# S5 rotations on VectorE over two buffers, and another order of projections, sums and roots in the mixer

**Profile.** One profiled execution on the slowest core, in us unless ns is written; L12 is line 12 of the kernel. 1 busy time (PEld: TensorE's weight loads), 2 busy tenths in 40 slices (PEclk: granted clock), 3 DMA queues, 4 the chain that ended last, 5 costly groups with the idle time before them and its releaser, 6 DMA issues.

```text
span 982.5 us, 18691 instructions; the slowest of 8 cores (980.0 to 982.5 us)
## 1 busy us (share of the span) xinstructions
PE 862.8 (88%) x6752; PEld 487.1 (50%) x6752; DVE 520.9 (53%) x885; ACT 480.0 (49%) x852; POOL 79.2 (8%) x149
## 2 busy tenths in 40 slices
PE   0466888889898988956999999999999999999997
PEld 0354656466665646533544444444444444444465
DVE  5777788898888889877133213221233203312123
ACT  5777776777767686454544512531145212421223
POOL 3002111202111110200004000000000000000000
PEclk9986989999898999977999999999999999999999
DMA  8727365465555645595839913110211102200121
GB/s 262 255 81 123 112 142 136 81 166 102 130 98 136 133 101 123 80 273 184 254 119 187 206 43 107 43 65 1 85 66 44 44 1 93 79 1 1 43 87 66
DMA packets 43485, 106.93 MB, mean 109 GB/s; under 512 B 5089, under 2 KB 18546, under 8 KB 42242
## 3 DMA queue, kind: packets, MB, share of 16 engines
q1 hardware_dynamic: 28562, 83.18, 25.9%
q0 software_dynamic: 14112, 19.93, 14.6%
q10 hardware_dynamic: 720, 2.62, 0.9%
HBM read 102.94 MB, written 34.23 MB: 140 GB/s over the span
## 4 chain that ended last, share of the span: by engine, by line
PE 71%; DVE 12%; ACT 9%; issue 5%; DMA 2%; DVEq 0%; SPq 0%; ACTq 0%
PE bankA L918 16%; PE bankV L918 16%; PE pairW L974 9%; PE pairO L974 8%; PE bankA L659 6%; PE pairO L905 3%; DVE tp L1682 2%; DMA wst<-w_in 2%; PE bankA L672 2%; PE pairW L905 2%; PE bankV L659 2%; DVE X L1686 2%; PE pairW L885 2%; DVE tq L1684 1%; DVE tq L1683 1%
## 5 line engine op out<-in xcount | busy, mean ns | idle before, releaser
L1778 DVE TENSOR_TENSOR actT<-sgt,bankV 128x512 bf16<-128x512 f32 (+1 forms) x110 | 66.3, 606 | 239.5 <-PE bankV L918 157.6
L1314 ACT ACTIVATE sgt<-bankA 128x512 f32<-128x512 f32 (+1 forms) x110 | 58.6, 533 | 166.4 <-PE bankA L918 156.4
L918 PE MATMUL bankA<-h2T,wgA 128*128 128x512 bf16 (+1 forms) x440 | 89.9, 347 | 0.2 <-ACT sgt L1314 0.2
L918 PE MATMUL bankV<-h2T,wuA 128*128 128x512 bf16 (+1 forms) x440 | 89.9, 347 | 0.2 <-DVE actT L1778 0.2
L918 PE MATMUL bankA<-h2T,wgB 128*128 128x512 bf16 (+1 forms) x440 | 89.9, 347 | 0.0
L918 PE MATMUL bankV<-h2T,wuB 128*128 128x512 bf16 (+1 forms) x440 | 89.9, 347 | 0.0
L659 PE MATMUL bankA<-hT,win 128*128 128x256 bf16 (+3 forms) x648 | 80.9, 285 | 6.7 <-ACT vb L1101 5.5
L659 PEld LDWEIGHTS bankA<-hT,win 128*128 128x128 bf16 (+1 forms) x648 | 63.3, 104 | 19.2 <-issue 8.9
L1793 DVE SCALAR_TENSOR_TENSOR ot<-pairW,fst,gpf_row 128x1024 f32<-128x1024 f32 x8 | 10.3, 1283 | 96.9 <-ACT fst L1370 96.9
L918 PEld LDWEIGHTS bankV<-h2T,wuA 128*128 128x128 bf16 x440 | 39.8, 98 | 41.8 <-issue 0.3
L918 PEld LDWEIGHTS bankV<-h2T,wuB 128*128 128x128 bf16 x440 | 39.8, 98 | 41.6
(11 more groups left out here) (314 smaller groups left out, 1484.8 us busy)
## 6 DMA issues: line engine op xcount, KB each, us to landing
x_scratch<-xf SPq DMA_DIRECT2D x17, 512.0 KB, 4.2
x1o<-x_scratch SPq DMA_DIRECT2D x17, 512.0 KB, 4.3
wst<-w_in SPq DMA_DIRECT2D x8, 1032.0 KB, 8.7
xt<-xp SPq DMA_DIRECT2D x16, 512.0 KB, 6.4
xf<-xp SPq DMA_DIRECT2D x16, 512.0 KB, 6.4
yp<-ot SPq DMA_DIRECT2D x16, 512.0 KB, 2.9
x1r<-x_scratch SPq DMA_DIRECT2D x13, 512.0 KB, 4.9
wg_bf<-w_gate POOLq DMA_DIRECT2D x32, 176.0 KB, 3.8
```

Source lines behind the costliest of these rows:

```text
L918: ins = mm(bk[:, 0:ng], lhsT=wt[half][:, kt, c0:c0 + 128], rhs=h2T[:, kt, 0:ng], start=kt == 0, stop=kt == 7)
L1314: actv(sgt[ff % 2][:, 0:ng], bank("a", "gate", gi, ff)[:, 0:ng], AF.Silu).then_inc(*T.up("act_ffn", ("free", "gate", gi, ff), ("sgt", gi, ...
L1778: tt(actT[:, ff, 0:ng], sgt[ff % 2][:, 0:ng], bank("v", "up", gi, ff)[:, 0:ng], ALU.mult).then_inc(*T.up("dve_ffn", ("free", "up", gi, ff) ...
```

**Starting point.**

- median of 3 runs: 984.21 us (983.51 to 985.07)
- profiled execution: 984.01 us
- its span, slowest core: 982.5 us (all cores 980.0 to 982.5)
- granted TensorE clock of that core: 0.953
- TensorE busy: 862.8 us, 88%
- VectorE busy: 520.9 us, 53%
- ScalarE busy: 480.0 us, 49%
- GpSimd busy: 79.2 us, 8%

**Reference program.**

```python
h = rms_norm(x, g_pre_mix)
q, k, v, g, gk_lr, u = split(h @ w_in)        # 256, 256, 512, 512, 16, 512 columns
# gated linear attention, 4 heads, chunks of 64 tokens
b = cumsum(log_sigmoid(gk_lr @ w_gk2 + b_gk) / 16)
att = tril((q * exp(b)) @ (k * exp(-b)).T)
o = att @ v + (q * exp(b)) @ S
S = exp(b_last) * S + (k * exp(b_last - b)).T @ v
o = rms_norm(o, gla_norm) * silu(g)
# S5: diagonal complex state h, 32 groups x 64 states
h_t = abar * h_{t-1} + B u_t
y = gelu(Re(C h) + D u)
y = rms_norm(y * sigmoid(y @ w_s5_glu), s5_norm)
x = x + rms_norm(concat(o, y) @ w_o, g_post_mix)
x = x + rms_norm((silu(h2 @ w_gate) * (h2 @ w_up)) @ w_down, g_post_ffn)   # h2 = rms_norm(x, g_pre_ffn)
```

**Change tried.** In both rotations of MIDS the additions are taken apart from the products. The four tiles alternate between two buffers (tq and what was tp), the other product is written straight to X (in the second rotation multiplied in place), and the addition of one tile is placed behind products of the next; explicit events between the steps stand in for the wait at the end of each tile. The number and the size of VectorE's instructions stay the same. Beside it the `yield` numbers move: on TensorE the q projection ahead of the S5 sum, the k projection between that sum and the sums of GLA squares (ssum), and the v projections between the two output products (F); on ScalarE the second copy of u, the squares and the roots of the S5 norm earlier, and the copies of v; on VectorE the GLU product, the scaling into mixs, and the residual addition apart from the product ahead of it. Two of GpSimd's conversions wait for the g projections where they waited for v.

```diff
--- before.py
+++ after.py
...
     spt, cb, ebt, enbt, qd, ki_t, kend_t, vb, sg = [r2[k] for k in ("spt", "cb", "ebt", "enbt", "qd", "ki", "kend", "vb", "sg")]
     X5, tp, tq, attT, kendT, Sgb, osq, rs, hT = [r2[k] for k in ("X5", "tp", "tq", "attT", "kendT", "Sgb", "osq", "rs", "hT")]
     eend = spt
+    tqs = [tq, tp]
     par_t = r2["params_sb"]
     Bre, Bim, Cre, Cim = [resh(par_t[:, 256 * i:256 * i + 256], [16, 16]) for i in range(4)]
     are, aim, ldt = [par_t[:, 1024 + 16 * i:1040 + 16 * i] for i in range(3)]
...
                 yield (32, 36)[ti]
                 g.wait_ge(*T.at("full", "F", blocks[i - 1].f0 + ti))
                 convert()
-            for ti in range(2):
-                yield (39, 41)[ti]
-                g.wait_ge(*T.at("full", "kv", i + 1, ti))
+            for par in range(2):
+                yield (39, 41)[par]
+                g.wait_ge(*T.at("full", "g", i + 1, par))
                 convert()
             if i == 1:
                 yield 43
...
             full(ins, "kl", b.idx)
             yield 24
             uproj(1)
-            yield 28
+            yield 27
             bk = take("v", "q", b.idx)
             fm(bk, 0, 128, 0)
             full(fm(bk, 128, 128, BT), "q", b.idx)
-            yield 30
+            yield 27.6
             bk = take("v", "k", b.idx)
             fm(bk, 256, 128, 0)
             full(fm(bk, 384, 128, BT), "k", b.idx)
-            yield 38
+            yield 33
             vproj(0)
-            yield 40
+            yield 34
             vproj(1)
             for par in range(2):
                 yield (43, 45)[par]
...
                                      rhs=qd[64 * par:64 * par + 64, pr, 64 * c:64 * c + 64], start=False, stop=c == 3,
                                      skip_group_check=True)
                 full(ins, "o", b.idx)
-            yield 27.2
+            yield 27.2 if b.first else 28
             ssum(b)
 
         def MIDS(b):
...
             sp = spt[:, 0:2 * ntb]
             seq("act_front", actv(sp, bank("a", "kl", b.idx)[:, 0:2 * ntb], AF.Exp, scale=-1.0), ("free", "kl", b.idx))
             actv(sp, sp, AF.Ln, bias=1.0).then_inc(*T.up("act_front", ("spt", b.idx)))
-            yield 26.5
+            yield 26.5 if b.idx <= 1 else 24.8
             uev(1)
             yield 29
             c = cb[:, 0:2 * ntb]
...
                 actv(ebl[:, :, 0:4], c3[:, :, 63:BT:64], AF.Exp, scale=-1.0 / 16).then_inc(*T.up("act_front", ("ebl", b.idx)))
             a.wait_ge(*T.at("dl", b.idx))
             actv(eend[:, 0:2 * ntb], sp, AF.Exp, scale=1.0 / 16).then_inc(*T.up("act_front", ("eend", b.idx), ("kend_exp", b.idx)))
+            yield 37
+            vev(0)
             yield 39.5
-            vev(0)
-            yield 42.5
             vev(1)
             yield 46
             if b.idx >= 1:
...
             actv(tz[:, :, 0:nt], W, AF.Tanh, scale=0.5).then_inc(*T.up("act_back", ("free", "glu", b.idx), ("gtanh2", b.idx)))
             if b.idx < LAST:
                 seq("act_back", actv(warm, one_t, AF.Ln))
-            yield 27
+            yield 24.5 if b.idx < LAST else 27
             a.wait_ge(*T.at("gv2", b.idx))
             if not b.first:
                 a.wait_ge(*T.at("full", "s5", b.idx - 1))
                 T.after(a, "act_back")
             actv(sqb[:, :, 0:nt], gv[:, :, 0:nt], AF.Square).then_inc(*T.up("act_back", ("sqb", b.idx)))
-            yield 28.5 if b.idx < LAST else 29
+            yield 26.5 if b.idx < LAST else 29
             a.wait_ge(*T.at("full", "s5", b.idx))
             if not b.first:
                 a.wait_ge(*T.at("mixs", b.idx - 1))
...
             X, nx = Xv(b), b.ncx
             C_, S_, R_ = tabs(b)
             x0 = 0 if b.first else 1
+            cols = slice(x0, x0 + nx)
+
+            def xin(ft):
+                rr = slice(4 * ft, 4 * ft + 4)
+                return rr, X[:, :, rr, cols].rearrange("p i r c -> p r i c"), tqs[ft % 2][:, :, :, 0:nx]
+
+            def products(ft):
+                rr, Xr, tq_ = xin(ft)
+                v.wait_ge(*T.at("full", "C", b.idx, ft))
+                bk = bank("v", "C", b.idx, ft).rearrange("p (r i c) -> p r i c", r=4, i=2)[:, :, :, 0:nx]
+                tt(Xr, bk, C_[:, rr, cols].unsqueeze(2).to_broadcast([128, 4, 2, nx]), ALU.mult).then_inc(*T.up("dve_s5"))
+                if ft >= 2:
+                    v.wait_ge(*T.at("xadd", b.idx, ft - 2))
+                tt(tq_[:, :, 0, :], bk[:, :, 1, :], S_[:, rr, cols], ALU.mult).then_inc(*T.up("dve_s5"))
+                stt(tq_[:, :, 1, :], bk[:, :, 0, :], -1.0, S_[:, rr, cols], ALU.mult, ALU.mult).then_inc(
+                    *T.up("dve_s5", ("free", "C", b.idx, ft), ("xprod", b.idx, ft)))
+
+            def added(ft):
+                _, Xr, tq_ = xin(ft)
+                v.wait_ge(*T.at("xprod", b.idx, ft))
+                tt(Xr, Xr, tq_, ALU.add).then_inc(*T.up("dve_s5", ("xadd", b.idx, ft)))
             for ft in range(4):
                 yield (4, 5, 10, 14)[ft]
-                v.wait_ge(*T.at("full", "C", b.idx, ft))
-                bk = bank("v", "C", b.idx, ft).rearrange("p (r i c) -> p r i c", r=4, i=2)[:, :, :, 0:nx]
-                rr = slice(4 * ft, 4 * ft + 4)
-                cols = slice(x0, x0 + nx)
-                tp_, tq_ = tp[:, :, :, 0:nx], tq[:, :, :, 0:nx]
-                T.after(v, "dve_s5")
-                tt(tp_, bk, C_[:, rr, cols].unsqueeze(2).to_broadcast([128, 4, 2, nx]), ALU.mult).then_inc(*T.up("dve_s5"))
-                tt(tq_[:, :, 0, :], bk[:, :, 1, :], S_[:, rr, cols], ALU.mult).then_inc(*T.up("dve_s5"))
-                seq("dve_s5", stt(tq_[:, :, 1, :], bk[:, :, 0, :], -1.0, S_[:, rr, cols], ALU.mult, ALU.mult),
-                    ("free", "C", b.idx, ft))
-                tt(X[:, :, rr, cols].rearrange("p i r c -> p r i c"), tp_, tq_, ALU.add).then_inc(*T.up("dve_s5"))
+                if ft == 0:
+                    T.after(v, "dve_s5")
+                products(ft)
+                if ft >= 1:
+                    added(ft - 1)
+            added(3)
             n = XCOL if b.first else 65
             for i in range(2):
                 yield (18, 21)[i]
...
             else:
                 carry(64, 64)
             no = SCOL if b.first else NCH
-            for ft in range(4):
-                yield (28, 32, 34, 38)[ft]
+
+            def xout(ft):
+                rr = slice(4 * ft, 4 * ft + 4)
+                return rr, X[:, :, rr, 0:no].rearrange("p i r c -> p r i c"), tqs[ft % 2][:, :, :, 0:no]
+
+            def crossed(ft):
+                rr, G, tq_ = xout(ft)
+                if ft >= 2:
+                    v.wait_ge(*T.at("hsub", b.idx, ft - 2))
+                tt(tq_[:, :, 0, :], G[:, :, 1, :], S_[:, rr, 0:no], ALU.mult).then_inc(*T.up("dve_s5"))
+                stt(tq_[:, :, 1, :], G[:, :, 0, :], -1.0, S_[:, rr, 0:no], ALU.mult, ALU.mult).then_inc(
+                    *T.up("dve_s5", ("hcross", b.idx, ft)))
+
+            def scaled(ft):
+                rr, G, _ = xout(ft)
+                v.wait_ge(*T.at("hcross", b.idx, ft))
+                tt(G, G, C_[:, rr, 0:no].unsqueeze(2).to_broadcast([128, 4, 2, no]), ALU.mult).then_inc(
+                    *T.up("dve_s5", ("hprod", b.idx, ft)))
+
+            def hsub(ft):
+                rr, G, tq_ = xout(ft)
                 if ft == 0 and b.idx >= 1:
                     v.wait_ge(*T.at("full", "E", b.idx - 1))
-                T.after(v, "dve_s5")
-                rr = slice(4 * ft, 4 * ft + 4)
-                G = X[:, :, rr, 0:no].rearrange("p i r c -> p r i c")
-                tp_, tq_ = tp[:, :, :, 0:no], tq[:, :, :, 0:no]
-                tt(tp_, G, C_[:, rr, 0:no].unsqueeze(2).to_broadcast([128, 4, 2, no]), ALU.mult).then_inc(*T.up("dve_s5"))
-                tt(tq_[:, :, 0, :], G[:, :, 1, :], S_[:, rr, 0:no], ALU.mult).then_inc(*T.up("dve_s5"))
-                seq("dve_s5", stt(tq_[:, :, 1, :], G[:, :, 0, :], -1.0, S_[:, rr, 0:no], ALU.mult, ALU.mult))
-                seq("dve_s5", tt(Hpb[:, rr, :, 0:no], tp_, tq_, ALU.subtract), ("Hpb", b.idx))
-                if ft == 3 and b.idx < LAST:
-                    seq("dve_s5", cp(X5[:, :, :, 0], c1))
+                v.wait_ge(*T.at("hprod", b.idx, ft))
+                tt(Hpb[:, rr, :, 0:no], G, tq_, ALU.subtract).then_inc(*T.up("dve_s5", ("hsub", b.idx, ft), ("Hpb", b.idx)))
+            yield 28
+            T.after(v, "dve_s5")
+            crossed(0)
+            scaled(0)
+            yield 28.1
+            crossed(1)
+            hsub(0)
+            scaled(1)
+            yield 30.5
+            crossed(2)
+            yield 31.5
+            hsub(1)
+            scaled(2)
+            yield 32
+            crossed(3)
+            yield 33.5
+            hsub(2)
+            yield 34
+            scaled(3)
+            yield 37
+            hsub(3)
+            yield 38.55
+            if b.idx < LAST:
+                v.wait_ge(*T.at("hsub", b.idx, 3))
```

(13 more changed lines are left out.)

**After the run.** Change in run time: -2.8%.

The changed kernel takes 0.9715 of the time of before, 95% interval 0.9637 to 0.9794; with 984.55 us before that is about 956.5 us. Of 952.88 us the span is 951.3 us, against 982.5.

What follows compares the result with a forecast made beforehand. The prediction saw the block as a ring of TensorE, ScalarE and VectorE, none saturated; gains of at most 3.1 us (TensorE) and 2.5 (VectorE) became 2.2 us over seven blocks, some 15 us, giving 969 us, range 959 to 979.

Steps and rivals of the forecast that it cites:

- the direction: Whole kernel: faster by over 0.2% at chance 0.90, within 0.2% at 0.04, slower by over 0.2% at 0.06.
- v as a cost: Block's end: second output product behind the v projection brings its root nearer the next masks, may give back about 1 us.
- TensorE's gain: Waits ahead of the S5 and GLA sums: q and k fill both, up to 3.08 us a block.
- the 5.63 us of q and k: TensorE behind the sums: q and k projections are 5.63 us of work that needs neither sum.
- VectorE's term: Rotations: dependent starts cost 0.20 us each, 3.2 us over eight rotations; interleaving takes some 2.5 us a block.
- the smaller of two engines' gains, less a discount: Pipelined blocks: TensorE at most 3.1 us, VectorE 2.5; both must shrink; 2.2 us a block taken.
- The term that was left out: End of the mixer: no gain named there; some 15 us over seven pipelined blocks, all ahead of the untouched FFN.
- the dependent starts on VectorE had to go as well: Rotations: without interleaving, VectorE with its remaining waits would hold the block near 41 us.
- the first output product might come to wait for mixs: Strongest adverse case: this wait and the late second root holding the masks cost 3 us a block, ending near 990 us.

Runs made afterwards that it cites:

- clock alone: The kernel before with useless products on TensorE, 16 ahead of the GLA sums and 10 ahead of the S5 sum: ratio 1.0023, 985.48 us.

**Why the direction was right and the size wrong.**

The kernel became 2.85% faster by the ratio, about 956.5 us; the forecast was 969 us, 1.5% faster, with 959 as its lower end. The undisturbed execution took 952.88 us, 31 us less than before: 23.6 in the seven pipelined blocks, where 15 were forecast, and 8.1 behind the last scan, where nothing was.

**The main cause.** The v projections, 3.45 us of TensorE's work, moved from behind the second output product of the block to a place ahead of it, and that product did not come later for it, since its start is set by VectorE's scaling of the GLA result (mixg). Before:

```profile
272.36 1.28 DVE L1666 SCALAR_TENSOR_TENSOR mixg<-pairO,vec_sb,rs 128x1024 bf16<-128x1024 f32 x1 [0.25 <-DVE Hpb L1731]
273.79 1.02 PE L905 MATMUL pairO<-wo,mixg_h 128*128 128x512 bf16 x4
277.24 3.62 PE L672 MATMUL bankA<-win,hT 128*128 128x512 bf16 x16
```

and after, with v (L673) first:

```profile
260.68 3.62 PE L673 MATMUL bankA<-win,hT 128*128 128x512 bf16 x16
263.37 1.27 DVE L1667 SCALAR_TENSOR_TENSOR mixg<-pairO,vec_sb,rs 128x1024 bf16<-128x1024 f32 x1
264.79 1.02 PE L906 MATMUL pairO<-wo,mixg_h 128*128 128x512 bf16 x4 [0.49 <-DVE mixg L1667]
```

Counted from the block's first scan (254.45 and 245.00), the second output product starts at 19.34 before and at 19.79 after. Before, the first output product ended just when mixg was ready; with useless products added only to keep TensorE's clock up, the first came earlier, and the second still started at 19.33. From the second output product to the next scan it was 24.05 us and is 20.3.

The rest of the change makes the room for v. TensorE needs 3.45 us for the first output product and 3.45 for v, so for a second one at 19.8 the first has to start 12.9 us behind the scan or earlier, and it moved from 15.69 to 12.23 in these blocks. Three things brought it there: q and k fill 2.06 us of the waits ahead of the sums (3.08 before, 1.02 after); the clock no longer falls to 0.50 behind them (q and k take 3.82 us instead of 5.63, the sums 1.20 instead of 2.13); and the earlier S5 root together with VectorE's new rotations has mixs ready. The kernels with a part left out or alone show it ("S5 root late" has the GLA sums ahead of the S5 sum as well; us from the block's first scan, medians of blocks 2 to 7, from the timelines):

```
                              first     mixg    second    second to    block
                              product   ready   product   next scan
before                         15.2     19.2     19.4       24.05      43.5
changed                        12.2     19.6     19.8       20.3       40.1
changed, but:
  rotations of before          13.3     18.8     21.7       21.1       43.4
  S5 root late                 14.7     20.8     23.3       20.3       43.5
  q and k behind the sums      15.0     19.6     21.7       20.3       41.9
  v behind second product      12.2     19.6     19.8       25.4       45.2
before, but:
  v ahead of second product    15.1     19.2     22.0       21.1       43.4
  all of VectorE's program     14.7     20.8     20.9       23.7       44.7
```

With any other part left out the first output product comes too late, v ends behind the time at which mixg is ready, and the second product waits for v; with the old rotations the first product, 2.97 us late for mixs in one block, also starts at the slow clock. With v alone put back, both products start as in the changed kernel, TensorE waits 3.94 us for mixg, and the kernel takes 990.85 us, 1.0069 of before: the block pays v again and, behind that wait, a slow clock (the second output product took 6.29 us for 3.45 in one block). Moving v alone gave 0.9974, because there was no free time ahead of the second product.

**The step that failed in the block: v as a cost.** The prediction took TensorE's gain to be the 3.08 us of waits at most, and counted the v projections ahead of the second output product only as something that brings its root closer to the next masks and may give 1 us back. Nothing was given back: from that product to the next scan it is 20.36 us, and was 24.05 with v in it, so 20.60 without. And the waits did not go: 1.02 + 1.89 + 0.49 us of waiting stand at the sums and output products of the changed block, 3.40 against 3.08 plus 0.65 elsewhere before. Of the 3.34 us by which this block is shorter, TensorE's busy time gives 2.97 (the same products at the full clock) and its idle time 0.37.

**Also missed: the clock.** The prediction took the 5.63 us of q and k as their cost; it is the cost at 1.2 GHz for most of the stretch. Taken alone that is worth nothing (filler products in the waits brought them to 3.66 us and the kernel to 1.0023 of before, because the output products then waited for mixs and mixg), but it is part of the room.

**VectorE's term: right in mechanism, and not additive.** The prediction gave interleaving 2.5 us a block and took the smaller of two engines' gains, less a discount: 2.2 us. Measured was 3.37. The start of the addition did move from 0.52 to 0.33 us behind the product before it, and 15 of the 16 dependent starts of a block are gone. But the parts do not add up, or take a minimum; each one by itself leaves the seven blocks about as long as they were or makes them longer, and taking any one away loses about half of their gain or more. In us over the seven blocks, against 302.1 before and 278.5 after: rotations alone 309.5, all of VectorE's program alone 312.6, clock alone 301.7, v alone 303.2; all but the rotations 299.6, all but the early S5 root 298.1, all but q and k 290.1, all but v 310.9. So TensorE's order, ScalarE's roots and VectorE's rotations can each alone keep the block at 42 to 45 us.

**The term that was left out: the end of the mixer, 8.1 us.** The prediction put the whole gain into the blocks. From the last scan to the first FFN product it was 43.8 us and is 35.7. Before, TensorE waited there 4.70 us for mixs and 5.31 us for a bank pair that only the scaling of the first output product frees; that scaling stood in VectorE's order behind two norms of the FFN's rows (fhnE). Rows of VectorE and of TensorE, before:

```profile
458.35 1.28 DVE L1769 SCALAR_TENSOR_TENSOR fhnE<-x1r,fst,gpreE 128x1024 bf16<-128x1024 f32 x1 [0.48 <-ACT fst L1302]
459.55 1.28 DVE L1758 SCALAR_TENSOR_TENSOR tmpo<-pairW,st,gpm_row 128x1024 f32<-128x1024 f32 x1
...
443.87 1.87 PE L905 MATMUL pairW<-wo,mixg_h 128*128 128x512 bf16 x4 [4.70 <-DVE mixs L1749]
...
461.09 1.01 PE L866 MATMUL pairW<-uT,DG 128*128 128x256 bf16 x2 [5.31 <-DVE tmpo L1758]
```

and after:

```profile
429.47 1.28 DVE L1811 SCALAR_TENSOR_TENSOR tmpo<-pairW,st,gpm_row 128x1024 f32<-128x1024 f32 x1
...
435.24 2.47 DVE L1824 SCALAR_TENSOR_TENSOR fhnE<-x1r,fst,gpreE 128x1024 bf16<-128x1024 f32 x2
...
417.83 1.86 PE L906 MATMUL pairW<-wo,mixg_h 128*128 128x512 bf16 x4 [1.91 <-DVE mixs L1802]
...
427.70 1.02 PE L906 MATMUL pairO<-wo,mixg_h 128*128 128x512 bf16 x4 [2.08 <-DVE mixg L1667]
...
432.83 0.60 PE L867 MATMUL pairW<-uT,DG 128*128 128x256 bf16 x2
```

The wait for the bank pair is gone: the scaling now comes ahead of those norms, whose place moved behind it, and the residual addition is apart from it. Which runs have this says the same: with all of VectorE's program changed and nothing else the stretch is 37.6 us, with the rotations alone 42.3, with v alone 44.0. With the rotations of before and everything else changed it is 37.1, and these 6.7 us are most of what that kernel gained in all (975.95 us). No run moves the norms or the residual addition alone.

**What was right.** The direction; that the dependent starts on VectorE had to go as well (without that the seven blocks keep 2.5 of 23.6 us); that the first output product might come to wait for mixs (1.89 us).

The early q projection also has a price in the first blocks: with q and k late it is 122.1 us to the scan of block 1 instead of 127.2. The timelines show where most of it lies. In the changed kernel the GLA sums of block 0 stand behind q, which takes 3.57 us at the slow clock, and start at 102.83 instead of 97.36; ScalarE's roots wait 7.62 us for them instead of 3.84. No run changes block 0 alone. Open is what the second copy of u, moved ahead on ScalarE, and the earlier GLU product on VectorE are worth: no run takes them apart from the rest.

**What to carry to other kernels.**

When several engines share a loop and each nearly fills it, find the one result that fixes a point in the block (here mixg) and ask what work lies ahead of it and what behind; moving work of another engine ahead of that point is worth its length, but only once there is room for it. Test such a change by leaving parts out of the whole, and not only by trying them one at a time: the rotations or the v projections alone moved the time by 0.3% either way, and taken out of the whole they cost 2.4% and 4.0% (975.95 and 990.85 us against 952.88). A group's duration after a wait has to be read beside its granted clock, and the last pass through a pipeline has to be summed by itself, since other work stands in its order.

**What was not expected of the hardware.**

TensorE's clock fell to 0.50 for some 6.8 us in a block in which it was busy 91% of the time, just behind a wait of 2.01 us, in a stretch of two us in which it had worked 0.33. A wait of 3.94 us brought the next sixteen products to 0.54 (6.29 us, and 3.45 at the full clock in the changed kernel). In the changed kernel waits of 1.02 and 1.89 us, with q, k and the sums around them, left it at 1.00.

A wait between two dependent VectorE instructions cost about 0.2 us, of instructions that take 0.41 and 0.69: where an instruction waits for its predecessor it starts 0.11 us after the end (247.40 behind 247.29), and where it does not, 0.09 before it (248.80 against 248.89). The Trainium skill, page "VectorE: DVE Perf Modes", section "The DRAIN you can't avoid", says that a semaphore behind each of eight copies cost nothing beside one behind the last. The instructions in these rows all signal a semaphore too; what costs here is to wait for it.
